# Copies of the old caches moved from GpSimd's and ScalarE's queues into SyncE's queue, stores of Y from SyncE to ScalarE

### What does this kernel compute?

```python
def window_attention_step(q, k, v, cache, rel_bias, sink):
    t = q.shape[1]
    kv_all = jnp.concatenate([cache, jnp.stack([k, v], axis=2)], axis=1)
    ...
    return o, kv_all[:, t:]

def merge_and_ffn(x, oa, ob, ga, gb, w_oa, w_ob, w_out, ln1_g, ln1_b, w_ffn_in, w_ffn_out, ln2_g, ln2_b):
    ...
    h = layer_norm(ALPHA * x + mix, ln1_g, ln1_b)
    gate, up = jnp.split(h @ w_ffn_in, 2, axis=-1)
    f = (jax.nn.silu(gate) * up) @ w_ffn_out
    return layer_norm(ALPHA * h + f, ln2_g, ln2_b)
```

### Which lines change?

All 18 pieces are issued by SyncE. Twelve go into its queue at twelve places of the stream, each directly before the load of the chunk named in the new `SHIFT_AT`, and before the wait for that chunk's buffer. The six others follow directly behind the last load of weights, without a wait. GpSimd and ScalarE copy no more caches, and ScalarE stores the two halves of Y after the square root of the second normalisation. SyncE still waits for all copies and for Y before the kernel ends.

```diff
-SHIFT_AT = (16, 18, 20, 22, 24, 26, 28, 30, 35, 37, 42, 44, 46, 48)
+SHIFT_AT = (19, 23, 27, 29, 31, 36, 38, 40, 41, 43, 46, 49)
...
 (block.sync, in the loop over the chunks)
+                if c in SHIFT_AT:
+                    sp.dma_start(*run_pair(*PIECES[SHIFT_AT.index(c)])).then_inc(copy_out, 16)
                 if c >= RING:
                     last = FREED[c - RING]
                     sp.wait_ge(chunk_used, last + 1)
...
                 sp.dma_start(dst, src).then_inc(raw_in[SLOT[c]], 16)
-            for b in range(2):
-                sp.wait_ge(y_done, b + 1)
-                sp.dma_start(o["y"][b], Y[0:M + T, b, :]).then_inc(y_out, 16)
+            for piece in PIECES[len(SHIFT_AT):]:
+                sp.dma_start(*run_pair(*piece)).then_inc(late_copy_out, 16)
...
 (block.gpsimd)
-            def shift(first, last):
-
-                for n, c in enumerate(SHIFT_AT):
-                    if first <= c < last:
-                        pool.wait_ge(chunk_used, c)
-                        pool.dma_start(*run_pair(*PIECES[n])).then_inc(copy_out, 16)
...
-            shifted = SHIFT_AT[0]
-            for g, job, when in ((1, 3, G_V3K3), (0, 4, G_V2K2), (2, 6, G_Q3QA)):
-                shift(shifted, USED[when])
-                shifted = USED[when]
+            for g, job in ((1, 3), (0, 4), (2, 6)):
                 pool.wait_ge(turn_copied, job)
...
-            shift(shifted, USED[G_KVQA])
...
-            shift(USED[G_KVQA], USED_CV)
...
-            shift(USED_CV, C_F1)
...
 (block.scalar, the end)
-            act.wait_ge(raw_in[SLOT[CHUNKS - 3]], landed(CHUNKS - 3))
-            for piece in PIECES[len(SHIFT_AT):]:
-                act.dma_start(*run_pair(*piece)).then_inc(late_copy_out, 16)
             root(1)
+            for b in range(2):
+                act.wait_ge(y_done, b + 1)
+                act.dma_start(o["y"][b], Y[0:M + T, b, :]).then_inc(y_out, 16)
```

### What did one profiled run look like?

One profiled execution on the slowest core, in us unless ns is written; L12 is line 12 of the kernel. 1 busy time (PEld: TensorE's weight loads), 2 busy tenths in 40 slices (PEclk: granted clock), 3 DMA queues, 4 the chain that ended last, 5 costly groups with the idle time before them and its releaser, 6 DMA issues.

```text
span 834.6 us, 6208 instructions; the slowest of 8 cores (827.6 to 834.6 us)
## 1 busy us (share of the span) xinstructions
PE 686.0 (82%) x2772; PEld 247.3 (30%) x2772; DVE 58.6 (7%) x167; ACT 39.9 (5%) x78; POOL 48.8 (6%) x106
## 2 busy tenths in 40 slices
PE   2999999995999999996878977777776777676765
PEld 0233333331344458332322222222222223222221
DVE  0010000010005210000020000000000000000002
ACT  0002000000002100000101100000000000000000
POOL 2038000000003010000000000000000000000000
PEclk9999999998899876997987878787799899989898
DMA  8999999999999999999999999999999999999995
GB/s 251 326 330 347 338 343 338 284 311 302 336 258 320 327 279 344 313 311 317 340 340 346 342 346 343 346 343 345 343 342 342 346 342 344 343 342 343 346 319 151
DMA packets 31222, 270.57 MB, mean 324 GB/s; under 512 B 8084, under 2 KB 10287, under 8 KB 14664
## 3 DMA queue, kind: packets, MB, share of 16 engines
q1 hardware_dynamic: 22972, 256.29, 92.3%
q0 software_dynamic: 3968, 12.30, 4.4%
q10 hardware_dynamic: 4256, 1.59, 1.2%
HBM read 264.23 MB, written 11.98 MB: 331 GB/s over the span
## 4 chain that ended last, share of the span: by engine, by line
DMA 54%; PE 44%; DVE 1%; issue 0%; SPq 0%
PE bank L809 43%; DMA raw<-in_w_f 38%; DMA raw<-in_w_pairs 9%; DMA raw<-in_w_out 4%; DMA raw<-in_w_f_tail 3%; PE bank L812 1%; DVE KT L702 0%; DVE Y L793 0%; DVE SA L686 0%; DVE U L786 0%; DVE STATS L775 0%; SPq L380 0%; DVE KT L701 0%; DVE VAR L782 0%; DVE MV L777 0%
## 5 line engine op out<-in xcount | busy, mean ns | idle before, releaser
L809 PE MATMUL bank<-raw,X1T 128*64 128x512 f32 x704 | 199.0, 718 | 57.3 <-DMA raw<-in_w_f 57.3
L809 PE MATMUL bank<-raw,XA 128*64 128x512 f32 (+3 forms) x480 | 165.6, 570 | 17.2 <-DMA raw<-in_w_pairs 17.2
L809 PE MATMUL bank<-raw,XQ 128*64 128x512 f32 x416 | 134.9, 660 | 11.6 <-DMA raw<-in_w_pairs 11.6
L809 PE MATMUL bank<-raw,HT 128*64 128x512 f32 x352 | 90.5, 658 | 35.1 <-DMA raw<-in_w_f 34.9
L809 PEld LDWEIGHTS bank<-raw,X1T 128*64 128x64 f32 x704 | 54.4, 160 | 192.3 <-issue 103.7
L809 PEld LDWEIGHTS bank<-raw,XA 128*64 128x64 f32 (+1 forms) x480 | 56.3, 159 | 116.3 <-issue 96.4
L809 PEld LDWEIGHTS bank<-raw,HT 128*64 128x64 f32 x352 | 30.4, 150 | 94.2 <-issue 91.6
L809 PEld LDWEIGHTS bank<-raw,XQ 128*64 128x64 f32 x416 | 33.4, 150 | 75.2 <-issue 59.8
L809 PE MATMUL bank<-raw,MIXT 128*64 128x512 f32 x128 | 33.4, 667 | 11.3 <-DMA raw<-in_w_out 11.3
L809 PE MATMUL bank<-raw,OAT 128*64 128x512 f32 x64 | 28.3, 594 | 0.0
L802 DVE TENSOR_TENSOR HP<-bank,SG 128x256 f32<-128x256 f32 x11 | 4.7, 425 | 265.6 <-ACT SG L569 265.6
(11 more groups left out here) (197 smaller groups left out, 241.1 us busy)
## 6 DMA issues: line engine op xcount, KB each, us to landing
raw<-in_w_f SPq DMA_DIRECT2D x64, 2048.0 KB, 32.6
raw<-in_w_pairs SPq DMA_DIRECT2D x20, 2048.0 KB, 25.9
raw<-in_w_gates SPq DMA_DIRECT2D x16, 2048.0 KB, 29.6
raw<-in_w_out SPq DMA_DIRECT2D x8, 2048.0 KB, 33.9
raw<-in_w_merge SPq DMA_DIRECT2D x6, 2048.0 KB, 26.5
raw<-in_w_kvqa SPq DMA_DIRECT2D x4, 1536.0 KB, 34.9
out_new_c<-in_c POOLq DMA_DIRECT2D x12, 384.0 KB, 8.7
raw<-in_c SPq DMA_DIRECT2D x4, 896.0 KB, 25.6
```

The lines of the kernel that those rows point to most:

```text
L809: return nc.tensor.matmul(out, lhsT, rhs, start=start, stop=stop, **kw)
```

### What were the times without the change?

| | before |
|---|---|
| time, median of 3 runs | 835.44 us (835.01 to 837.04) |
| the profiled execution: its own time | 836.4 us |
| its span on the slowest core | 834.6 us (cores 827.6 to 834.6) |
| TensorE matmul busy | 686.0 us (82%) |
| VectorE, ScalarE, GpSimd busy | 58.6, 39.9, 48.8 us |
| DMA, mean over the span | 270.57 MB, 324 GB/s |
| SyncE's queue (q1) | 256.29 MB, 92.3% of 16 engines |
| GpSimd's queue (q0) | 12.30 MB, 4.4% |
| ScalarE's queue (q10) | 1.59 MB, 1.2% |

### What was predicted before the run?

The prediction took the weights' DMA stream, full until the last weights at 821.31 us, as the bound. A gain of 4.2 us, with some 1.5 given back by the copies, made about 2.7 us less: 832.7 us, range 829.5 to 836.0.

### What happened to the run time?

About level: a run takes 0.38% more time than it did.

The changed kernel is slower: 838.34 us against 834.82 us (medians of 20 runs each), ratio 1.0038 with a 95% interval of 1.0026 to 1.0050. A second comparison of the same two kernels gave 1.0023 (1.0011 to 1.0035). On the mean span of the eight cores, which scatters less than the slowest core, that second comparison shows 834.97 us against 832.24 us, 2.7 us more.

The account below looks back on a forecast made before the run.

Parts of the forecast that it names:

- The step that failed: Middle of the stream: the queue that issues the other twelve pieces changes nothing in the sum, as only bytes count.
- Two pieces fewer in the middle: Middle of the stream: two pieces of 393 KB, 2.1 us each at 188 GB/s, land the last weights about 4.2 us earlier.
- The six pieces at the end: Behind the last weights: 2.36 MB at 188 GB/s takes 12.5 us, ending at 832.5; copies give back some 1.5 us.
- A reading that misled: Start to last weights: DMA engines are full until 821.31 us, and TensorE near the end waits for the last weights.
- The stores of Y: End of the kernel: Y, issued at 829.09 us before, would be issued at about 825 and stored among the six copies.
- The other side: Dense stage and end: SyncE's pieces stop weights behind them, late copies delay Y's stores 3 us; 838.5 us; chance of slower 0.15.

### Why was the prediction wrong?

The forecast was 2.7 us less; measured were 3.5 us more on the medians, and 2.7 us more on the mean span in a second comparison.

**The main cause** of the slower kernel is that the twelve copies in the middle of the stream are issued into SyncE's queue, among the loads of weights, and no longer into GpSimd's. With that part alone (fourteen pieces in SyncE's queue, the end as before) the kernel took 1.0024 of the kernel before, beside 1.0023 for the whole change on the same chip; the mean span over the cores rose by 2.8 and 2.7 us. With SyncE's queue kept and the old places in the stream restored it took 1.0041; with GpSimd's queue and the new places 1.0007. With the twelve pieces back in GpSimd's queue and the rest of the change kept it took 1.0005. So it is the queue, not the places, and not the end of the kernel.

**The step that failed** said that it changes nothing which queue issues the twelve pieces, since the DMA engines are full either way and only bytes count. In the pair of kernels with fourteen pieces the engines are shown full either way (share 0.99), but the rate isn't the same: over the first 430 us the cores moved 314.1 GB/s with the pieces in SyncE's queue and 316.3 GB/s with them in GpSimd's, about 3 us of that stretch, while behind 430 us both kernels ran at 343 to 344. In a second pair on another chip, with twelve pieces, the 5,600th packet of weights ended 2.1 us later with SyncE's queue (there the places differed too). Nothing gives this back, since TensorE waits for weights from there until the last full chunk has landed.

What makes it cost stays open. The engines were no more idle: the times of their packets over 140 to 430 us sum to 289.6 us for each engine with SyncE's queue and to 288.7 us with GpSimd's. And two things changed together. The copies share a queue with the loads, and they are issued into a queue of another kind (the profile calls SyncE's `hardware_dynamic` and GpSimd's `software_dynamic`). No run put the twelve pieces into ScalarE's queue, which is `hardware_dynamic` too and holds no weights, so the runs don't say which of the two counts. The Trainium skill, page "DMA: Bandwidth & Descriptors", section "Queues, rings and completion order", says that an engine takes turns between the queues that have work for it. The runs show that the copies are cheaper in GpSimd's queue than in SyncE's, but not that this is the reason.

**Two pieces fewer in the middle** were to land the last weights 4.2 us earlier. That step was right in kind and too small: with fourteen instead of twelve pieces in the middle the weights behind them ended 5.4 us later in one pair of kernels, and 5.2 us in another (426.9 against 421.7 us at the 5,900th 16 KB packet), 2.6 to 2.8 us for a piece against the 2.1 us forecast from 188 GB/s. A piece reads and writes DRAM, so 188 GB/s copied is 376 GB/s read and written, beside 344 for weights alone. The Trainium skill, page "HBM Reference", section "Specifications (TRN2)", gives about 358 GB/s for each core when both of a pair stream; that would make a piece about 2.2 us, an estimate by that page, and the trace's 2.6 to 2.8 us is above it.

**The six pieces at the end** were to give back 1.5 us of the 4.2. This is the term that was missed by most: they cost 5 to 6 us. The 1.5 also had no working: the prediction's own end of the copies, 832.5 us against a span of 834.6 us, leaves a gain of 2.1 us and not the 2.7 forecast. The prediction let the weights end as if the copies weren't there and only asked when the copies end. The stretch from TensorE's start on the last full chunk to the matmul for the second normalisation's mean was 13.2 us before and 18.3 us after; 12.5 us with the six left out, and 12.7 us with them held until the last weights had landed. So the copies slow the last weights by some 6 us. They stand behind the weights in the queue, yet on the slowest core the first packet of a copy started at 812.7 us, and the last weights released TensorE at 825.88 us. From 818 to 821 us the DMA engines were full and 229 of the 249 GB/s were copies. Packets of weights of 8 KB that started over 4 us behind TensorE's start on the last full chunk took 0.46 us each, against 0.31 us with the six left out. The trace doesn't name the engine of a packet, so it is a reading and not shown that engines done with their share of the weights start on the copies while others still load. The Trainium skill, page "DMA: Bandwidth & Descriptors", section "Two DMAs through the same engine are not ordered", says: "Nothing at all orders DMAs across the 16 engines." The trace agrees: packets of copies moved while loads ahead of them in the queue were still under way.

**A reading that misled** stands under both: the prediction took the DMA engines to be full until the last weights, at 821.31 us, and TensorE to be waiting for them until then. In that kernel's slowest core the engines were 71% busy at 810 to 815 us and 13% at 818 to 821 us, and TensorE worked from 814.04 us on with waits of at most 0.85 us. The chain of waits names the transfer that ended last, not how long TensorE stood still for it. The end was set by TensorE, with little to spare for a DMA stream that gets slower.

**The sum** by measured terms: 5.2 to 5.4 us gained from the two pieces, 2 to 3 us lost to the queue and 5 to 6 us lost at the end make 2 to 4 us more, as measured. Of the 6 us between forecast and result, the end accounts for the larger part and the queue for the rest. Against the kernel before, the end and the two pieces cancel: with the twelve pieces in GpSimd's queue and the rest of the change kept, the kernel took 1.0005 (0.9992 to 1.0019). Leaving the six late pieces out of the changed kernel gave 0.9972. Holding them back until the last weights had landed was worse, 1.0059: on the slowest core they then ran at 156 GB/s, 2.5 us each, and the stores of Y came behind them.

**The stores of Y** from ScalarE were to be issued at about 825 us and stored among the copies, at little cost. The size came out, the mechanism was not put to the test: from the matmul for the second normalisation's mean to the end it is 7.4 to 8.9 us, against 7.4 to 8.5 us before, because Y was issued only at 830.86 us on the slowest core and the copies had ended at 830.9 us. Where copies were still in flight, with the six held until the last weights had landed, they cost much: Y was issued from 831.39 us on, its first packet moved at 839.1 us, and from that mean to the end it took 12.8 to 15.9 us. That the stores of Y went free in the changed kernel is luck: the weights were so late that the copies had finished first.

**The other side** named in the prediction, copies in SyncE's queue that hold up the weights behind them and late copies that delay Y's stores by 3 us, at 838.5 us, is close to the measured 838.34 us. That the number fits is in part luck: the hold-up in the middle is shown, as a rate lower by 0.7%, the delay of Y's stores, real when the copies were held back with a wait, is not there in the changed kernel, and the late copies hit the last weights instead.

### What carries over to other kernels?

Where DMA sets the time, a full DMA share doesn't say that two orders or queues are equal: compare GB/s over the stretch and the moment at which a given packet of weights ends. Before copies move into the queue of a saturated stream of loads, measure it: here it cost 0.2 to 0.4%, and GpSimd's queue was the cheaper one. Price a copy from DRAM to DRAM by how much later the loads behind it end (2.6 to 2.8 us here), not by the rate of a stretch of copies (2.1 us by the one read here). And don't call a copy free because it stands behind the last load of a stream: here such copies ran beside the last loads and cost 5 to 6 us, and with a wait for the last load they held up the final stores instead. Four pieces held until the third last chunk had landed, as in the kernel before, cost 2.5 us less than the same four without a wait.

### What did the runs show of the hardware beyond that?

- The DMA share is the mean of 16 engines, and it falls step by step at the end of a stream: with the late copies left out it was 0.78, 0.52 and 0.12 in three successive stretches of 5 us. The reading that the engines run dry one after the other fits this; the trace doesn't name them. TensorE hardly waited meanwhile. Core 2 of that kernel, stretches and then timeline:

```profile
810.00:815.00 5.00, 3.65 (x16) 1.26 (x16) 0.00 (x0) 0.00 (x0) 0.00 (x0) 1.00 0.78 294
815.00:820.00 5.00, 3.95 (x20) 1.68 (x22) 0.00 (x0) 0.00 (x0) 0.00 (x0) 1.00 0.52 167
820.00:825.00 5.00, 4.80 (x24) 1.58 (x22) 0.70 (x1) 0.00 (x0) 0.00 (x0) 1.00 0.12 51
```

```profile
816.05 7.09 PE L793 MATMUL bank<-raw,HT 128*64 128x512 f32 x32 [1.22 <-DMA raw<-in_w_f]
823.34 3.65 PE L793 MATMUL bank<-raw,HT 128*64 128x512 f32 x16 [0.20 <-DMA raw<-in_w_f_tail]
```

- Copies at the end, with no weights in flight, ran at 156 GB/s on the slowest core with the engines 0.89 busy, less than half of the 344 GB/s of weights. On two other cores of the same execution it was 226 and 227 GB/s with the engines 0.92 and 0.88 busy, so the rate of such a copy is not one number.
- A queue of its own did not let a small store pass copies in flight: with six copies under way in SyncE's queue, Y's stores of 200 KB in ScalarE's queue, issued from 831.39 us on, moved their first packet at 839.1 us. With the copies over, the first packet came 0.8 us behind the issue (830.86 and 831.7 us in the changed kernel).
- Four comparisons, on at least three chips, gave medians of 834.8 to 840.8 us for one kernel, a spread of 0.7%, nearly twice the effect of the change.
